# Output projections and branches ordered by when block 0's input is reckoned ready, and block 0 first in the MLA attention

## The diff under test

`group`'s loop body becomes a method `take`. A new method `as_ready` picks the next unit: of the two blocks, the one whose input the plan's clock reckons to be there, block 0 on a tie; block 0 may be at most eight units ahead, and block 1 never passes block 0. It serves the gMLP output projection, the MLA output projection (both were in halves), the two branches (block 0's four units, then block 1's) and the last projection (lag 7). In the MLA attention, block 0's chain is begun ahead of block 1's, where it was the other way round; the chains of the second block's two attentions stay as they are, block 1's first.

```diff
@@ -415,29 +415,53 @@
-        for b, i in order:
-            ... (the body of take, below)
+        self.run([(g, b, i) for b, i in order])
+
+    def run(self, order):
+
+        for g, b, i in order:
+            self.take(g, b, i)
+
+    def as_ready(self, g, lead=8):
+
+        n, at = len(g.units), [0, 0]
+
+        def ready(b):
+            return max(self.done.get(arrival(b, kt)[0], 1e8) for kt, _, _, _, _, _, arrival in g.pieces[at[b]])
+
+        while at[1] < n:
+            now, ways = self.clock["PE"], []
+            if at[0] < n and at[0] - at[1] < lead:
+                ways.append((max(ready(0), now), 0))
+            if at[1] < at[0]:
+                ways.append((max(ready(1), now), 1))
+            when, b = min(ways)
+            if when > now:
+                self.pass_time()
+                self.pump()
+                continue
+            self.take(g, b, at[b])
+            at[b] += 1
+
+    def take(self, g, b, i):
+        n = len(g.units)
+        if g.units[i] == min(g.last_unit(p[4]) for p in g.pieces[-1] + g.pieces[0]):
+            self.finish(b)
+        if i == 0:
+            while not self.pair_free():
+                self.pass_time()
+            self.take_pair((*g.name, b), g.emptied_by(b))
+        self.wait_for(*{arrival(b, kt)[0] for kt, _, _, _, _, _, arrival in g.pieces[i]})
+        self.step((g, b, i))
+        self.need(g.units[i])
+        us = sum(matmuls(width, 3) for _, _, _, width, _, _, _ in g.pieces[i])
+        self.clock["PE"] = max(self.clock["PE"], self.split_done[g.units[i]]) + us
+        if b == 1:
+            self.used([(g.units[i], None)])
+        if i == n - 1:
+            self.chain(b, *g.chain(b))
+        self.turn()
+        self.pump()
-def in_halves(n):
-
-    return [(b, i) for i0 in (0, n // 2) for b in range(NB) for i in range(i0, i0 + n // 2)]
@@ -755,9 +779,9 @@
-        g = Group(("gmlp_out",), yT, out_of(tbank, "yT"), add_chain("gmlp_out", True, "f1"), 8, in_halves(16))
+        g = Group(("gmlp_out",), yT, out_of(tbank, "yT"), add_chain("gmlp_out", True, "f1"))
         groups["gmlp_out",] = g.add(w_gmlp_out, [(0, BANK, "D0"), (BANK, BANK, "D1")])
-        plan.group(g)
+        plan.as_ready(g)
@@ -805,7 +829,7 @@
-            for b in (1, 0):
+            for b in range(NB):
                 first = [plan.seen(*c, half_, k) for c in (("kT",), ("qn",)) for k in range(2)] + [plan.seen("qr_turn", half_, b)]
                 plan.chain(2, *first, *att_items("mla", b, half_, 2 * half_ + b))
@@ -814,9 +838,9 @@
-        g = Group(("mla_out",), nT, o_arrival, add_chain("mla_out", True, "f3"), 4, in_halves(8))
+        g = Group(("mla_out",), nT, o_arrival, add_chain("mla_out", True, "f3"))
         groups["mla_out",] = g.add(w_o, [(0, BANK, "D0"), (BANK, BANK, "D1")])
-        plan.group(g)
+        plan.as_ready(g)
@@ -879,10 +903,10 @@
             groups["branch", k] = g.add(w_branch[k], [(0, BANK, "D0"), (BANK, BANK, "D1")])
-            plan.group(g)
-        g = Group(("x_out",), mT, out_of(tbank, "mT"), add_chain("x_out", False, "f5"), 7)
+            plan.as_ready(g)
+        g = Group(("x_out",), mT, out_of(tbank, "mT"), add_chain("x_out", False, "f5"))
         groups["x_out",] = g.add(w_out, [(0, BANK, "D0"), (BANK, BANK, "D1")])
-        plan.group(g)
+        plan.as_ready(g)
```

## The computation

```python
for layer in range(2):                                   # first block
    h = h + 0.5 * rms_norm(swiglu(rms_norm(h), ...))     # 1024 -> 2816 -> 1024
    n = rms_norm(h)
    m = gmlp_mixer(n) if layer < 1 else mla_mixer(n, k_nope, k_rope, v)
    h = h + rms_norm(m)
    h = h + 0.5 * rms_norm(swiglu(rms_norm(h), ...))
# mla_mixer, for each block of 128 queries:
#   p = softmax(causal(q_nope @ k_nope + q_rope @ k_rope)); o = p @ v ;  return o @ w_o
# gmlp_mixer: return (u * sv) @ w_out
# second block: x += 0.5 * swiglu(x)
#   merged = sigmoid(ga) * (o_a @ w_branch_a) + sigmoid(gb) * (o_b @ w_branch_b)
#   x += merged @ w_out ;  x += 0.5 * swiglu(x)
```

## The kernel as it stood

| | before |
|---|---|
| time, median of 3 runs | 1636.43 us (1635.81 to 1637.46) |
| profiled execution: its time | 1635.47 us |
| profiled execution: span | 1633.7 us, mean granted TensorE clock 0.991 |
| TensorE busy | 1592.1 us (97%) |
| VectorE busy | 965.5 us (59%) |
| ScalarE busy | 774.9 us (47%) |
| chain that ended last | PE 93%, DVE 4%, ACT 1%, POOL 1% |

### One profiled run, no edit

The page is one execution under the profiler, slowest core; times in us unless marked ns, Lnnn a source line. Parts: engine busy times, 40 slices in busy tenths (PEclk is TensorE's granted clock), DMA queues, the critical chain, the costliest instruction groups (busy, mean ns, idle before and its releaser), DMA issues.

```text
span 1633.7 us, 19832 instructions
## 1 busy us (share of the span) xinstructions
PE 1592.1 (97%) x7758; PEld 1311.5 (80%) x7758; DVE 965.5 (59%) x1247; ACT 774.9 (47%) x1020; POOL 77.8 (5%) x127
## 2 busy tenths in 40 slices
PE   8999999999999899999899999999999889999998
PEld 6788888888888788887778888888887667888887
DVE  6655578655544765437666553755457866675442
ACT  5544454554544555436545543644446435465431
POOL 2000011010000100001000000000002210000000
PEclk9999999999999899999999999999999989999999
DMA  7755566546645465555247554655564433655552
GB/s 255 247 187 173 182 218 203 186 156 216 206 155 174 137 224 175 186 156 164 74 162 241 167 199 150 198 184 183 169 176 138 129 106 97 222 181 187 177 169 73
DMA packets 129996, 285.16 MB, mean 175 GB/s; under 512 B 15522, under 2 KB 30112, under 8 KB 129904
## 3 DMA queue, kind: packets, MB, share of 16 engines
q1 hardware_dynamic: 126784, 275.37, 52.0%
q0 software_dynamic: 2640, 7.59, 1.7%
q10 hardware_dynamic: 480, 0.93, 0.1%
HBM read 282.78 MB, written 1.06 MB: 174 GB/s over the span
## 4 chain that ended last, share of the span: by engine, by line
PE 93%; DVE 4%; ACT 1%; POOL 1%; DMA 0%; issue 0%; SPq 0%; DVEq 0%; ACTq 0%; POOLq 0%
PE ps L957 29%; PE ps L959 29%; PE ps L958 29%; PE ps L947 4%; DVE w_lo L1472 1%; PE ps L1176 1%; PE ps L1029 0%; PE ps L1146 0%; PE ps L1142 0%; DMA w_raw<-in_ffn_w_up 0%; PE ps L1129 0%; POOL stat L2014 0%; DVE stat L1747 0%; PE ps L1139 0%; PE ps L1131 0%
## 5 line engine op out<-in xcount | busy, mean ns | idle before, releaser
L1472 DVE TENSOR_TENSOR w_lo<-w_raw,w_hi 128x1024 fp32r<-128x1024 f32 (+2 forms) x525 | 629.8, 1216 | 413.9 <-ACT w_hi L1243 409.3
L1243 ACT ACTIVATE w_hi<-w_raw 128x1024 fp32r<-128x1024 f32 (+2 forms) x525 | 546.1, 1053 | 471.2 <-PE ps L959 439.0
L957 PE MATMUL ps<-w_hi,nT_hi 128*128 128x512 f32 (+2 forms) x1504 | 580.3, 386 | 16.2 <-DVE w_lo L1472 8.4
L959 PE MATMUL ps<-w_hi,nT_lo 128*128 128x512 f32 (+2 forms) x1504 | 567.3, 377 | 0.0
L958 PE MATMUL ps<-w_lo,nT_hi 128*128 128x512 f32 (+2 forms) x1504 | 566.6, 377 | 0.0
L957 PEld LDWEIGHTS ps<-w_hi,nT_hi 128*128 128x128 f32 x1504 | 286.1, 190 | 70.8 <-DVE w_lo L1472 12.4
L959 PEld LDWEIGHTS ps<-w_hi,nT_lo 128*128 128x128 f32 x1504 | 286.1, 190 | 52.4
L958 PEld LDWEIGHTS ps<-w_lo,nT_hi 128*128 128x128 f32 x1504 | 286.6, 191 | 47.2
L957 PE MATMUL ps<-w_hi,f_hT_hi 128*128 128x512 f32 x528 | 209.3, 396 | 0.0
L959 PE MATMUL ps<-w_hi,f_hT_lo 128*128 128x512 f32 x528 | 208.4, 395 | 0.0
L958 PE MATMUL ps<-w_lo,f_hT_hi 128*128 128x512 f32 x528 | 208.2, 394 | 0.0
(11 more groups left out here) (288 smaller groups left out, 1026.9 us busy)
## 6 DMA issues: line engine op xcount, KB each, us to landing
w_raw<-in_ffn_w_gate SPq DMA_DIRECT2D x264, 256.0 KB, 3.1
w_raw<-in_ffn_w_up SPq DMA_DIRECT2D x264, 256.0 KB, 3.7
w_raw<-in_ffn_w_down SPq DMA_DIRECT2D x132, 512.0 KB, 3.9
w_raw<-in_w_in SPq DMA_DIRECT2D x36, 512.0 KB, 3.7
w_raw<-in_gmlp_w_in SPq DMA_DIRECT2D x32, 512.0 KB, 4.8
w_raw<-in_gmlp_w_out SPq DMA_DIRECT2D x16, 512.0 KB, 4.5
w_raw<-in_mla_w_o SPq DMA_DIRECT2D x8, 512.0 KB, 4.0
w_raw<-in_w_out SPq DMA_DIRECT2D x8, 512.0 KB, 5.2
```

The lines of the kernel that those rows point to most:

```text
L957: e.matmul(dst, x[0], w[0], start=start, stop=False, skip_group_check=True)
L959: return e.matmul(dst, x[1], w[0], start=False, stop=stop, skip_group_check=True)
L1243: e.activation(w_hi[:, j % SPLIT, 0:a * w], w_raw[:, j % RAW, 0:a * w], ACT.Copy).then_inc(hi_made.sem, hi_made.mark(j))
L1472: e.tensor_tensor(w_lo[:, j % SPLIT, 0:a * w], w_raw[:, j % RAW, 0:a * w], hi.bitcast(F32), ALU.subtract).then_inc(lo_made.sem, lo_made.ma ...
```

## Timing with the edit

New time over old: 0.9942, so faster.

| | before | after |
|---|---|---|
| time, median of 4 runs each | 1636.12 us (1634.62 to 1637.46) | 1626.89 us (1625.52 to 1627.01) |
| ratio, 95% interval | | 0.9942 (0.9925 to 0.9959) |
| profiled execution: time, span | 1635.47, 1633.7 us | 1625.52, 1623.7 us |
| mean granted TensorE clock | 0.991 | 0.994 |

The account below looks back on a forecast made before the run. TensorE was taken to bound the kernel, so only its idle time and lost clock could be gained: 3.6 + 2.3 + 1.7 + 1.7 = 9.3 us, less about 3.5, about -6 us, giving 1630.5 us, range 1626 to 1636.

Parts of the forecast that it names:

- The place: Whole kernel: the sum lies in the MLA stage, with nothing to gain around the gMLP projection and the last projection.
- The first wait: MLA stage: 3.6 us for block 0's second-half softmax norm, to be filled by projection units 0 to 3.
- The second wait: Start of the next feed-forward: 2.3 us for block 0's norm and transposes, gone if block 0 runs up to eight ahead.
- the deduction: MLA stage: about 3.5 us, an estimate, taken off the 9.3 us, leaving about -6 us.
- block 1's chain: End of the MLA projection: block 1 still ends last, its chain must fit under block 0's first units; part of 3.5 us.
- the weight ring: MLA projection: eight held units leave two of ten ring places for the next weights; part of about 3.5 us.
- another softmax order: MLA attention: the first-half softmax gets another order; part of the about 3.5 us taken off.
- the gross sum: MLA stage: both waits and the clock lost behind them, 3.6 + 2.3 + 1.7 + 1.7 = 9.3 us.
- starve the next feed-forward: Next feed-forward: lacks split weights; with waits after the reordered softmax about 1640 us; slower 0.10.
- The clock terms: Behind the two waits: clock 0.75 over 6.80 us and 0.72 over 6.00 us, 1.7 us lost each.

## Looking back

### Why the prediction was right, and where its size was off

**The main cause.** The kernel gained 9.2 us (1636.12 to 1626.89) because TensorE lost two long waits in the MLA stage, of 3.6 and 2.3 us, and the drops of its granted clock behind them. In the stretch from 784 to 862 us the waits fell from 8.0 to 2.1 us, and the clock, 0.75 over 6.80 us and 0.72 over 6.00 us before (1.7 us lost each time), is 1.00 after. That is 5.9 + 3.4 = 9.3 us; between two marks on TensorE, one shortly before the MLA attention and one at the start of the second block's attention, 9.33 us were measured.

**The place was right.** The prediction put the whole gain in the MLA stage and none around the gMLP projection and the last one, where TensorE was already busy 54.00 of 54.00 and 55.71 of 56.00 us. With all other projections changed and the MLA stage left alone, the kernel took 1635.67 us against 1636.37, and the stage was as long as before (+0.09 us).

**The first wait: right, but the chain order is one way of several.** The prediction said that with block 0's attention chain begun first its first half is done earlier, so that units 0 to 3 of the projection fill the gap. So it was. The last thing that these units need is the low part of block 0's first-half output, which VectorE makes. It was done 33.7 us behind the first of these marks before, 29.5 us behind it after, and 25.0 us behind it with the chain order changed alone. Before, it stood on VectorE behind block 1's maximum until 813.70 us, and the transposes that TensorE's order put ahead of the units waited until 813.10 us for a norm behind the same maximum; so from 809.57 us on TensorE had nothing in its order that it could run.

The prediction did not see that the chain order isn't needed. With both stated orders left as they were, and the plan only made to wait for the projection's first input before it takes an accumulator, the low part was done 26.6 us behind the mark, the transposes stood behind the units, the wait was gone, and the kernel took 1629.44 us against 1634.89. The order by readiness holds that same wait for the input. So each part of the change closes the first wait by itself: the chain order alone gave 5.7 us between the marks, the projection's order alone, which also shortens the second wait, 8.9 us, both together 9.3 us. They overlap; the parts of a change to a planned order can't be added up. That the place of the low part on VectorE and that of the transposes on TensorE both had to change is read from the rows; no run changed one alone.

The Trainium skill, "TensorE: Matmul & The Clock Gate", section "Step-by-step: what each phase is for", says that TensorE may pull weight loads ahead, while the products themselves stay in program order. The trace agrees: with the chain order alone, the transposes' input was done at 814.6 us, but they started at 817.25 us, behind a unit that waited until 815.76 us for a split weight.

**The second wait: right.** It was put down to block 0 ending only four units before block 1. The changed kernel with the lead cut from eight units to four had the wait of 2.3 us again, to the tenth, and took 1629.05 us against the 1626.89 us of the whole change. With block 0 ending five units ahead, 0.4 us of it were left.

**The failed step: the deduction.** From 9.3 us the prediction took off about 3.5 us, for block 1's chain, for the weight ring and for another softmax order, and so came to -6 where -9.2 us was measured, inside the range by 0.9 us. Neither block 1's chain nor the ring cost anything: from 809 to 862 us TensorE was busy 53.00 of 53.00 us. The reordered softmax and what follows it did bring new waits of 1.5 and 0.6 us, but three old ones of 0.9, 0.8 and 0.4 us went, 2.1 us for 2.1 us. That these cancel, so that the gross sum of 9.3 us was met to the tenth, is luck; nothing in the prediction says so. The new wait of 1.5 us is the old mechanism at a smaller size: the low part of block 0's output still stands on VectorE behind block 1's maximum. Nor did block 0, eight units ahead, starve the next feed-forward, which was the way in which the prediction saw the kernel getting slower.

**What stays open.** The clock terms were right for the kernel before, but they aren't a fixed price of a wait. Behind a wait of 2.3 us at the same place the clock was 0.72 over 6 us in the kernel before, in the one with all other projections changed and in the one whose plan waits for the input before the accumulator; it was 1.00 with the chain order alone and with the lead of four. Each of these is read from one execution, and the mean granted clock of one and the same kernel varied between executions: from 0.987 (1638.76 us) to 0.994 (1635.20 us) in 15 executions of the kernel before. Whether the drop goes with the kernel or with the execution these runs do not settle, and 1.7 of the 9.3 us hang on it. Why the old planning method put block 0's low part behind block 1's maximum, and the transposes ahead of the units, was not followed further than this: having it wait for the input before the accumulator is enough to move both.

### What to carry to other kernels

Where the order on each engine is fixed beforehand, look at each wait of the limiting engine for the work behind it in its queue, and for what that work still needs on the other engines. Here the next units lacked only a short step (0.68 us) that stood on VectorE behind 2.4 us of another block's maximum; such a step belongs ahead of the long one, and the limiting engine's own steps that need the long one belong behind the units. Follow the parts by block before calling work ready: two rows of one line, 805.31 and 813.02 us, were two blocks' low parts. Where two halves take turns on the limiting engine, let one end ahead by at least the time of the chain that turns its output into the next input: here 8 units (11 us) were enough, 5 units were 0.4 us short and 4 units 2.3 us. Before taking a sum down by an estimate of what comes back, look whether the stretch has a wait of that kind already; without one, say the gross sum as the likeliest case and put the fear into the range.

### What the runs showed of the hardware

The same idle time of 2.3 us cost 2.4 us in one kernel, with the granted clock at 1.00 behind it, and in others some 1.7 us more, with the clock at 0.72 over the 6 us behind it, 1.2 GHz for part of that stretch. In the kernel before, products of 128x512 that followed 0.23 us apart at 2.4 GHz followed 0.43 us apart behind the first wait, until 817 us.
